# An embedding's product beside squares and root, a gate added by pieces, experts' sums as two parts, and unread products on TensorE

## The diff under test

The product with the embedding is issued inside `norm_columns`, as soon as the banks that it writes have been read. The gate is multiplied and added in four pieces of 256 columns. An expert's sum is split: ScalarE makes `YH` (fp32r) and VectorE `YL`, and each is multiplied with the turned picks. `keep_busy` issues products whose result nobody reads, ahead of the turning, and in some places nine of them behind it. `DIST` now shares memory with `PL`.

```diff
@@ -186,7 +186,6 @@
     GC = sb("gated_columns", [P, 2, S])
     SG = sb("silu_columns", [P, 2, S])
     IDENT = sb("identity", [P, P])
-    DIST = sb("distance", [P, 384])
     CAUS = sb("causal", [P, 384])
     LEVEL = sb("level_masks", [P, 8, P], U8)
     RESET = sb("chunk_reset", [P, S])
@@ -213,7 +212,11 @@
     idle = sb("nothing", [P, 1])[:, :]
     COUNT = sb("expert_counts", [P, NE + 1], I32)
     PL = sb("layer_columns", [P, 712])
+    DIST = PL[:, 0:384]
     B2 = sb("compressed_bias", [NC, 2, HD])
+    YH = sb("expert_sum_high", [P, D], F32R)[:, :]
+    YL = sb("expert_sum_low", [P, D], F32R)[:, :]
+    PICKRS = [sb(f"places_turned_{k}", [P, TT, P], F32R)[:, :, :] for k in range(2)]
     B1 = sb("compressing_bias", [GROUPS * NC, 512])
     ARENA = sb("arena", [P, 11264])
     PS = nc.alloc_psum_tensor("banks", [P, 8, 512], F32)
@@ -406,7 +409,14 @@
 
     DIAG = GC[:, 0, :].rearrange("p (t n) -> p t n", t=TT)
 
-    def norm_columns(gain, first, loaded=(), parts=True, full=False, rows=False):
+    def keep_busy(n, count, ops):
+
+        for _ in range(count):
+            pe.matmul(bank(n), ops[:, 0, 0:P], ops[:, 0:2, :], start=True, stop=True)
+
+    def norm_columns(gain, first, loaded=(), parts=True, full=False, rows=False, meanwhile=None, busy=None):
+
+
 
 
         begin()
@@ -416,6 +426,10 @@
             return bank(4 + i).rearrange("p (k t) -> p k t", k=2)
 
         def tensor():
+            if meanwhile is not None:
+                meanwhile()
+            if busy:
+                keep_busy(*busy)
             banks_free()
             for t in range(TT):
                 pe.wait_ge(rows_v.sem, rows_v.at(t + 1))
@@ -426,6 +440,8 @@
                         last = pe.matmul(turned_bank(i)[:, k, t * P:(t + 1) * P], X[:, t, c * P:(c + 1) * P], DIAG[:, t, :],
                                          start=True, stop=True)
                 last.then_inc(turned.sem, turned.one())
+            if busy and busy[2] is AH:
+                keep_busy(0, 9, AH)
 
         def scalar():
             earlier(act, x_done, x_in, turned, rows_v, step, W.used, evac_v, blocks, gate_low, finish_v)
@@ -491,7 +507,7 @@
     def seen(n):
         return bank(4 + n % 4).rearrange("p (s n) -> p s n", s=2)
 
-    def projections(first, forms, copies):
+    def projections(first, forms, copies, use=None):
 
 
         begin()
@@ -514,6 +530,9 @@
         def vector():
             for n in range(len(forms)):
                 W.vector_low(first + n + 2)
+                if use is not None:
+                    vec.wait_ge(evac.sem, evac.at(n + 1))
+                    use(n)
 
         tensor()
         scalar()
@@ -1045,7 +1064,7 @@
 
 
     def recurrent_mixer():
-        norm_columns(GAINS[:, 2, :], b_in)
+        norm_columns(GAINS[:, 2, :], b_in, busy=(4, 18, AH))
         used[0] = 0
         qT, kT, F_, B_ = room(HEADS, S), room(HEADS, S), room(HEADS, S), room(HEADS, S)
         v, gate, qm = room(TT, 768), room(TT, 768), room(2, S)
@@ -1233,7 +1252,7 @@
         SHIFT = room(TT)
         FRAW = room(WIDE)
         g_moe = GAINS[:, 5, :]
-        norm_columns(g_moe, moe_w, parts=False, rows=True)
+        norm_columns(g_moe, moe_w, parts=False, rows=True, busy=(0, 16, AH))
 
 
 
@@ -1348,7 +1367,7 @@
 
         def pick_copy_scalar(k):
             act.wait_ge(p_turned.sem, p_turned.at(k + 1))
-            act.copy(PICKTS[k % 2], bank(2)[:, 0:TT * P].rearrange("p (t n) -> p t n", t=TT)).then_inc(p_copied_a.sem, p_copied_a.one())
+            act.copy(PICKRS[k % 2], bank(2)[:, 0:TT * P].rearrange("p (t n) -> p t n", t=TT)).then_inc(p_copied_a.sem, p_copied_a.one())
 
         def scatter_tensor(k, t):
 
@@ -1357,8 +1376,9 @@
             if t:
                 pe.wait_ge(x_done.sem, x_done.at(4 * k + 2))
             for h in range(2):
-                pe.matmul(bank(2 + h), PICKTS[k % 2][:, t, :], YA[:, h * 512:(h + 1) * 512], start=True,
-                          stop=True).then_inc(
+                cut = slice(h * 512, (h + 1) * 512)
+                pe.matmul(bank(2 + h), PICKRS[k % 2][:, t, :], YH[:, cut], start=True, stop=False)
+                pe.matmul(bank(2 + h), PICKRS[k % 2][:, t, :], YL[:, cut], start=False, stop=True).then_inc(
                     valued.sem, valued.one())
 
         def scatter_vector(k, t):
@@ -1368,9 +1388,17 @@
                 vec.scalar_tensor_tensor(part, bank(2 + h), COMB[:, t, k:k + 1], part, ALU.mult, ALU.add).then_inc(
                     x_done.sem, x_done.one())
 
+        def sum_scalar(k):
+
+            act.wait_ge(W.used.sem, W.used_at[down_piece((k + 1) * pairs - 1)])
+            if k:
+                act.wait_ge(valued.sem, valued.at(4 * k))
+            act.copy(YH, PS[:, 0:2, :].rearrange("p a b -> p (a b)")).then_inc(finish_a.sem, finish_a.one())
+
         def sum_vector(k):
-            vec.wait_ge(W.used.sem, W.used_at[down_piece((k + 1) * pairs - 1)])
-            vec.tensor_copy(YA, PS[:, 0:2, :].rearrange("p a b -> p (a b)")).then_inc(evac_v.sem, evac_v.one())
+            vec.wait_ge(finish_a.sem, finish_a.at(k + 1))
+            vec.tensor_tensor(YL, PS[:, 0:2, :].rearrange("p a b -> p (a b)"), f32(YH), ALU.subtract).then_inc(
+                evac_v.sem, evac_v.one())
 
 
 
@@ -1466,6 +1494,9 @@
                 e, p = divmod(n, pairs)
                 if n:
                     W.scalar_high(down_piece(n - 1))
+                if e and p == 1:
+                    sum_scalar(e - 1)
+                if n:
                     gated_scalar(n - 1)
                 if e < NE - 1 and p in (7, 8):
                     hidden_high_scalar(e + 1, p - 7)
@@ -1481,6 +1512,7 @@
                     W.scalar_high(piece(n + 1, 1))
             W.scalar_high(down_piece(steps - 1))
             gated_scalar(steps - 1)
+            sum_scalar(NE - 1)
 
         def vector():
             pick_vector(0)
@@ -1702,7 +1734,7 @@
                          (LN.rearrange("p a b -> p (a b)"), dr["gmlp_ln"][layer].broadcast_to([P, D])),
                          (FING[:, :], dr["post_mix_g"][layer].broadcast_to([P, D]))):
             act.dma_start(dst, src).then_inc(layer_in.sem, layer_in.one())
-        norm_columns(g_pre, first, (columns_in,), full=True)
+        norm_columns(g_pre, first, (columns_in,), full=True, busy=None if layer else (4, 70, AH))
 
 
 
@@ -2315,6 +2347,7 @@
 
             begin()
             ssq, total = stat(4), stat(2)
+            read = []
 
             def scalar():
                 for t, h, sem, value in made:
@@ -2330,6 +2363,8 @@
                     vec.wait_ge(squared.sem, squared.at(i + 1))
                     cut = slice(h * 512, (h + 1) * 512)
                     last = vec.tensor_tensor(MX[:, t, cut], rows_of(t, h), FING[:, cut], ALU.mult)
+                chained(last)
+                read.append(step.n)
                 chained(vec.tensor_reduce(total, ssq.rearrange("p (t h) -> p t h", t=TT), AX_X, ALU.add))
                 vec.tensor_scalar(total, total, 1.0 / D, EPS, ALU.mult, ALU.add).then_inc(averaged.sem, averaged.one())
                 vec.wait_ge(rooted.sem, rooted.at(1))
@@ -2341,6 +2376,7 @@
 
             scalar()
             vector()
+            return read[0]
 
         add_normed(made, lambda t, h: bank(4 + 2 * t + h))
 
@@ -2348,16 +2384,14 @@
         earlier(act, x_done, finish_v)
         act.dma_start(FING[:, :], dr["post_ffn_g"][layer].broadcast_to([P, D])).then_inc(layer_in.sem, layer_in.one())
         act.dma_start(PLT.rearrange("p a b -> p (a b)"), dr["p_columns"][layer]).then_inc(layer_in.sem, layer_in.one())
-        norm_columns(g_ffn, conv_w[layer])
+        norm_columns(g_ffn, conv_w[layer], busy=(0, 30, AH))
         made = feed_forward(conv_w[layer], FTILES, (taps, CV))
-        add_normed(made, lambda t, h: bank(2 * t + h))
-
-
-
-        begin()
+        read = add_normed(made, lambda t, h: bank(2 * t + h))
+
+
 
         def ple_tensor():
-            banks_free()
+            pe.wait_ge(step.sem, read)
             earlier(pe, layer_in)
             c = proj_w[layer]
             w = RAW[:, c % RAWS, :].rearrange("p (k n) -> p k n", k=2)
@@ -2369,18 +2403,22 @@
                                          start=i == 0, stop=i == 1)
             W.release(c, last)
 
-        W.sync_loads(proj_w[layer])
-        ple_tensor()
-        norm_columns(g_ple, ple_w[layer])
+        embedded = PS[:, 0:4, :].rearrange("p (t h) n -> p t h n", t=TT)
+
+        def gate_embedding(n):
+
+            if n == 0:
+                vec.wait_ge(W.used.sem, W.used_at[proj_w[layer]])
+            part = MX[:, :, n * 256:(n + 1) * 256]
+            chained(vec.tensor_tensor(part, part, embedded[:, :, n // 2, n % 2 * 256:(n % 2 + 1) * 256], ALU.mult))
+            mine = X[:, :, n * 256:(n + 1) * 256]
+            vec.tensor_tensor(mine, mine, part, ALU.add).then_inc(x_done.sem, x_done.one())
+
+        norm_columns(g_ple, ple_w[layer], meanwhile=ple_tensor)
         if layer + 1 < NL:
```

(9 more changed lines are left out.)

## What the kernel has to compute

```python
# 256 rows of 1024 values; first block: 2 mixers, a dense SwiGLU, 8 experts (top 2); then two layers of:
def second_block(x, p, ...):
    for i in range(DEPTH):
        a = rms_norm_2(h, pre_mix_g[i])
        ...                                          # branches of attention and gating, w_o
        h = h + rms_norm_2(mix, post_mix_g[i])
        f = conv_ffn(rms_norm_2(h, pre_ffn_g[i]), w_up[i], conv_w[i], conv_b[i], w_down[i])
        h = h + rms_norm_2(f, post_ffn_g[i])
        gate = jax.nn.sigmoid(rms_norm_2(h, ple_norm_g[i]) @ w_ple_gate[i])
        h = h + gate * (p[i] @ w_ple_proj[i])        # the embedding's product and its gate

def moe_swiglu(h, w_router, w_gate_up, w_down):
    ...
    for e in range(N_EXPERTS):
        gt, up = jnp.split(t @ w_gate_up[e], 2, axis=-1)
        y = (jax.nn.silu(gt) * up) @ w_down[e]
        out = out + combine[:, e:e + 1].astype(t.dtype) * y
```

## Baseline

| | |
|---|---|
| time, median of 3 runs | 2666.52 us (2662.49 to 2669.41) |
| profiled execution: time, span | 2667.3 us, 2665.9 us |
| PE (TensorE) busy | 2349.3 us, 88% |
| DVE (VectorE) busy | 1806.1 us, 68% |
| ACT (ScalarE) busy | 1338.1 us, 50% |
| mean granted TensorE clock | 0.922 of full speed |
| HBM read | 548.54 MB, 206 GB/s over the span |

### One profiled run, no edit

How to read it: one execution, slowest core, us unless ns; L and a number is a source line. 1 busy time by engine, 2 the same in 40 slices (tenths; PEclk the granted TensorE clock), 3 DMA queues, 4 the chain that set the end, 5 groups by cost and what they waited for, 6 DMA issues and landing times. The chain is left out here.

```text
span 2665.9 us, 33041 instructions
## 1 busy us (share of the span) xinstructions
PE 2349.3 (88%) x13432; PEld 2050.8 (77%) x13433; DVE 1806.1 (68%) x2180; ACT 1338.1 (50%) x1437; POOL 0.2 (0%) x5
## 2 busy tenths in 40 slices
PE   3958999956899999999999999779779978968997
PEld 3947998956787878787878787577679968757995
DVE  3354555474589898888898888645478853548883
ACT  3343333423577777676777677535343333534332
POOL 0000000000000000000000000000000000000000
PEclk9967999976899999999999999989789987978998
DMA  4312554400499999989999999633044432304550
GB/s 178 139 52 69 184 189 159 174 16 32 158 348 351 352 352 344 345 338 357 343 359 350 351 352 353 261 120 143 32 153 182 185 132 88 143 32 154 190 186 36
DMA packets 78814, 551.78 MB, mean 207 GB/s; under 512 B 9834, under 2 KB 10632, under 8 KB 12484
## 3 DMA queue, kind: packets, MB, share of 16 engines
q1 hardware_dynamic: 74160, 540.05, 54.2%
q10 hardware_dynamic: 4500, 9.58, 1.0%
HBM read 548.54 MB, written 1.05 MB: 206 GB/s over the span
## 5 line engine op out<-in xcount | busy, mean ns | idle before, releaser
L131 DVE TENSOR_TENSOR weights_low<-weight_ring,weights_high 128x2048 fp32r<-128x2048 f32 x504 | 1152.4, 2291 | 350.8 <-ACT weights_high L121 341.5
L121 ACT CAST weights_high<-weight_ring 128x2048 fp32r<-128x2048 f32 x504 | 960.0, 1908 | 165.9 <-PE banks L149 131.4
L147 PE MATMUL banks<-weights_high,hidden_columns_high 128*128 128x512 f32 (+1 forms) x1680 | 609.6, 363 | 33.6 <-DVE hidden_columns_low L375 11.5
L149 PE MATMUL banks<-weights_high,hidden_columns_low 128*128 128x512 f32 (+1 forms) x1680 | 589.8, 351 | 0.0
L148 PE MATMUL banks<-weights_low,hidden_columns_high 128*128 128x512 f32 (+1 forms) x1680 | 589.3, 351 | 0.0
L147 PE MATMUL banks<-hidden_columns_high,weights_high 128*128 128x256 f32 x1312 | 376.4, 287 | 36.2 <-DVE hidden_columns_low L842 20.3
L147 PEld LDWEIGHTS banks<-weights_high,hidden_columns_high 128*128 128x128 f32 x1680 | 329.8, 196 | 77.1 <-issue 30.6
L148 PE MATMUL banks<-hidden_columns_low,weights_high 128*128 128x256 f32 x1312 | 375.6, 286 | 0.0
L149 PE MATMUL banks<-hidden_columns_high,weights_low 128*128 128x256 f32 x1312 | 375.3, 286 | 0.0
L148 PEld LDWEIGHTS banks<-weights_low,hidden_columns_high 128*128 128x128 f32 x1680 | 330.1, 196 | 37.0 <-issue 3.4
L149 PEld LDWEIGHTS banks<-weights_high,hidden_columns_low 128*128 128x128 f32 x1680 | 328.7, 196 | 38.7
(11 more groups left out here) (355 smaller groups left out, 1906.9 us busy)
## 6 DMA issues: line engine op xcount, KB each, us to landing
weight_ring<-in_moe_ff SPq DMA_DIRECT2D x336, 1024.0 KB, 5.9
weight_ring<-in_conv_ff SPq DMA_DIRECT2D x66, 1024.0 KB, 4.8
weight_ring<-in_dense_ff SPq DMA_DIRECT2D x33, 1024.0 KB, 4.8
weight_ring<-in_w_in SPq DMA_DIRECT2D x18, 1024.0 KB, 4.8
weight_ring<-in_b_w_in SPq DMA_DIRECT2D x13, 1024.0 KB, 4.8
weight_ring<-in_a_w_in SPq DMA_DIRECT2D x10, 1024.0 KB, 4.8
weight_ring<-in_cmp_w SPq DMA_DIRECT2D x8, 1024.0 KB, 4.8
weight_ring<-in_w_o SPq DMA_DIRECT2D x8, 1024.0 KB, 5.9
```

The lines of the kernel that those rows point to most:

```text
L121: act.copy(self.high[:, s % PARTS, :], self.raw[:, c % RAWS, :]).then_inc(self.high_made.sem, self.high_made.one())
L131: vec.tensor_tensor(self.low[:, s % PARTS, :], self.raw[:, c % RAWS, :], f32(self.high[:, s % PARTS, :]), ALU.subtract).then_inc(self.low_ ...
L147: pe.matmul(to, lh, rh, start=first, stop=False)
L149: return pe.matmul(to, ll, rh, start=False, stop=last)
```

## On the chip

Faster: a run takes 1.7% less time than it did.

| | before | after |
|---|---|---|
| time, median | 2666.51 us | 2621.84 us (2618.01 to 2623.55) |
| ratio to before, 95% interval | | 0.9832 [0.9814, 0.9849] |
| span of the profiled execution | 2665.9 us | 2616.7 us |

The account below looks back on a forecast made before the run. It took TensorE's waits and low clock to bound the embedding's layers, and TensorE, almost never idle, the experts. Gains of 31, 10 and 9 us made 50, shaded a little for new waits to 2620 us, range 2602 to 2642.

Parts of the forecast that it names:

- the embedding: End of two layers: early product and gate added by pieces save 15.5 us a layer, 31 us in all.
- The product runs beside the residual's update, squares and root: Each of two layers' ends: product waits only for its banks' last read, taking 8.5 us off the path.
- The product takes 7 us: Embedding's product at two layers' ends: with under 2 us of TensorE idling ahead, 7 us instead of 9.38.
- Turning and first projections stay at 2.4 GHz: Behind the embedding's product: transposing product and first projections keep full clock, another 3.5 us a layer.
- Gate by pieces: Layer's end: two short VectorE operations behind the last piece where four of 1.2 us stood, 3.5 us.
- Experts, 15 us less what the second hop costs, so 10: Experts' put-back: fp32r pairs replace 32 fp32 products, 15 us; the sum passing ScalarE then VectorE leaves 10.
- Unread products, 9 us: Products nobody reads fill TensorE's idle gaps to keep the clock up, 9 us net over several stretches.
- Feed-forward: Ahead of each of two feed-forwards: 30 unread products fit into the idle gap, 3.5 us gained each.
- Dense part: Unread products at the dense part: 2 us gained.
- Mixer: Unread products at the recurrent mixer: 2 us gained.
- Second block's first layer: 70 unread products start late behind the barrier and may end 5 us past the ready rows: 2 us lost net.

## Review

### Why the prediction was right, and where its terms missed

The prediction was 2620 us, 47 us off, with 31 from the embedding, 10 from the experts and 9 from the unread products; measured were 2621.8 us and 44.7 us off. The total came close although two terms were mis-sized. **The main cause is the embedding's part:** the product with the embedding issued as soon as its banks are read, and the gate multiplied and added by pieces. With it alone the kernel took 2634.8 us against 2667.4, 32.5 us faster, some three quarters of the whole.

- *The product runs beside the residual's update, squares and root, 8.5 us a layer.* Right. Before, a product of 9.38 us stood between the update and the squares. After, it starts when its banks have been read, and the turning (the product that transposes and scales the rows) waits for its end: from the update's start to the turning it is 6.16 us instead of 15.14, 9.0 us less.
- *The product takes 7 us, as TensorE idles under 2 us ahead of it.* Right: 1.51 us of idling, 7.13 us. How much the clock does was tested. With the product left in its old place and 20 products whose result nobody reads ("unread") ahead of it, it took 7.10 us and the kernel 2658.3 us, 9.1 us faster, of which the trace gives 3.5 us a layer to product and turning. In the changed kernel the clock gives 5.2 of the 15.4 us a layer (2.3 in the product, 2.9 in the turning), the gate's pieces 3.5, and the overlap the other 6.7.
- *Turning and first projections stay at 2.4 GHz, 3.5 us.* The turning did (3.73 us for 6.64). The first projections in the changed kernel did not: TensorE idles 1.89 us between the two, and the granted clock was 0.50 for 3.4 us from there. With the embedding's part alone, behind the same 1.89 us, it was 1.00. It came to 2.9 us, and to 4.4 alone.
- *Gate by pieces, 3.5 us a layer.* Right: 4.87 us of VectorE behind the last piece became 1.41. With the four long operations put back the kernel took 2631.5 us, 7.2 us more by the ratios.
- *Experts, 15 us less what the second hop costs, so 10.* The sum is near, but by two sizes that partly cancel, which is luck. With the experts' part alone the kernel was 11.9 us faster (2655.5 us). The forecast had 32 fp32 products at 0.93 us each, from a row of two that took 1.98 us with its drain; among other products two of them hold TensorE for 1.72 us, and the four fp32r products in their place for 0.92. That is 0.40 us for each of the 28 products of the first seven experts, 11.2 us instead of 15. The sum's second hop, taken as 5 us, costs nothing there, as the sum is ready 3.3 us before TensorE reads it; behind the last expert TensorE idles 2.36 us for it instead of 1.32, about 1 us. The Trainium skill, FP8 and Floating Point Precision, TensorE Precision Notes, has true fp32 go through the array four times; the traces agree, with 0.86 us for one fp32 product of 512 columns and 0.23 us for one of fp32r.
- *Unread products, 9 us.* **This is the step that failed, by its size.** The forecast had 3.5 us for each feed-forward, 2 each for the dense part and the mixer, and 2 lost at the second block's first layer. Without any unread product the kernel took 2621.0 us, 0.9820 [0.9804, 0.9836] of the kernel before, against 0.9832 [0.9814, 0.9849] with them, so their net is nothing that these runs resolve. The traces show why, stretch by stretch.
  - Feed-forward: the turning gets 2.3 us shorter, but TensorE then still waits 3.08 us for the weights' low part, the clock falls there, and the first projections run longer at 1.2 GHz (for 6 us from their start, where it was 4). From this turning to the embedding's it is 207.1 us, 208.3 without unread products: 1.2 us are left, not 3.5.
  - Dense part: from its turning to the mixer's turning the profiled executions took 197.9 us twice and 200.9 us three times without unread products, and 198.1 us three times with them. So there was at most 3 us to win, in some executions only, and the execution that the forecast was read from was one of the 197.9.
  - Mixer: from its turning to the experts' routing 221.8 us, 225.7 before, 4.0 less and more than the forecast's 2. 1.5 of it is the turning. The other 2.5 lie behind it, where the code is the same and the clock was low for less time (75 us of the stretch instead of 82 to 83); it was so in all three traces with unread products and in none of the five without. Why stays open.
  - Second block's first layer: its 70 unread products start when the barrier behind the experts lets go, take 17.99 us and hold the ready turning back by 5.2 us. The first projection comes 28.1 us behind the barrier, 25.8 in the kernel before and 24.7 without unread products. Some of that comes back, as the clock is low for less time behind it: up to the feed-forward's turning the loss is 2.7 us against before and 1.5 against none. The forecast's 2 us lost is near. With 44 in place of the 70 this stretch took 5.2 us less than with 70.
  - Embedding's layers: in the three traces with unread products the clock fell between turning and first projections there; in the two kernels that have the early product and no unread ones it did not. That is 1.5 us lost in each layer. Whether the unread products bring it about was not tested.
  - Routing: the turning wins 2.8 us; the first products of the experts then run at half clock for a while (0.63 us a row instead of 0.39), and nothing is left: from the turning's start to the end of the first expert's first group of projections it is 35.6 us in both kernels.

The windows behind the point on the embedding's layers, the changed kernel first and then the one without unread products, both in the first of the two layers, with the first projections in the second row:

```profile
2138.00:2140.00 2.00, 1.28 (x7) 1.31 (x8) 1.09 (x3) 2.00 (x2) 0.00 (x0) 0.74 0.98 399
2140.00:2142.00 2.00, 2.00 (x11) 2.00 (x11) 2.00 (x2) 1.98 (x2) 0.00 (x0) 0.50 0.52 171
```

```profile
2144.00:2146.00 2.00, 1.16 (x10) 1.19 (x11) 1.09 (x3) 2.00 (x2) 0.00 (x0) 1.00 1.04 437
2146.00:2148.00 2.00, 2.00 (x19) 2.00 (x18) 2.00 (x2) 1.98 (x2) 0.00 (x0) 1.00 0.51 179
```

The same instructions after the same idling of 1.89 us, once at half clock (11 products in 2 us) and once at full (19). Against the kernel without unread products these stretches sum to 4.2 + 2.4 us won, 1.5 + 3.0 lost, and nothing or 3 us won at the dense part: between 2 and 5 us, too little for runs whose intervals are 4 to 5 us to either side.

### What to carry to other kernels

Look for a product that stands alone between two serial chains of other engines and whose operands are there early, and issue it at the moment its own operands and banks allow. Here that took 6.7 us of waiting off each layer, and the turning behind it ran at 2.4 GHz without a single unread product. Unread products that cover one gap and leave a second of 2 to 3 us behind it moved the low clock from the first work to the next, and kept 1.2 of 2.3 us. Even where they left no gap they were no sure gain: 4.0 us at the mixer, nothing at the routing. Count them against when TensorE can start them, not against the idle time that the old trace shows: 70 behind a barrier cost 1.5 us more than none, and 44 cost 3.7 us less than none.

### What the runs showed of the hardware

- The granted clock fell or did not fall after the same 1.89 us of idling and the same instructions (0.50 behind it in the changed kernel, 1.00 in the one without unread products). A gap of this size has no fixed price. The Trainium skill, TensorE: Matmul & The Clock Gate, What's actually happening, says that the window in which the monitor behind the gate looks at TensorE runs free of the kernel's start. The traces agree as far as they can: five executions whose code is the same up to there took 197.9 us (two) or 200.9 us (three) for the dense part, with the granted clock low for 3.3 or 9.8 us.
- The experts, over 1000 us of the same instructions at a clock near 1.00 (0.5 for 26 to 31 us of them in each of the five), took 1033.9, 1034.2, 1036.1, 1038.6 and 1041.4 us from the routing's turning to the barrier's end in the five kernels with the two-part sums, and 1049.0, 1045.1 and 1046.1 us in the three without: one trace of each is not enough to read a gain of less than some 7 us there, and the comparison of times was.
